# A fifth down-projection chunk as seven block products, and a mixer that divides its probabilities before turning them

## The diff under test

The list SEVEN gets chunk 8, so that chunks 7 and 8 are both done in seven products, with 16 slots in place of 15 for each layer. The high parts of the first eight chunks of inner rows get a buffer of their own, in the memory of the mixer's parameters (whose load moves behind the fifth weight chunk of the mixer and the end of the first layer), and the low parts are written over the inner rows themselves. Their splitting moves into the loop of gate and up products, every second step. In the mixer the probabilities are multiplied by the reciprocal of their sum on VectorE before they are turned; the turned reciprocals and what belonged to them are gone.

```diff
-SEVEN = (1, 3, 5, 7)
+SEVEN = (1, 3, 5, 7, 8)
...
+        h_hi = h_high[:, :].rearrange("p (g c) -> p g c", g=8)
+        h_lo = h_low[:, :].rearrange("p (g s) -> p g s", g=NG)
+        def hidden_high(g):
+            return h_hi[:, g, :] if g < 8 else hth[:, g - 8, :]
...
-            sp.dma_start(par[:, :], a["par1"]).then_inc(par_landed, 16)
...
+                if i == 4:
+                    sp.wait_ge(resid_done, 4)
+                    sp.dma_start(par[:, :], a["par1"]).then_inc(par_landed, 16)
...
                 pe.wait_ge(gu_read, NG * f + 20)
                 for g in range(ND):
-                    pe.wait_ge(ht_lo, ND * f + g + 1)
+                    pe.wait_ge(ht_lo, ND * f + max(g + 1, 8))
                     take(C_DN[f] + place(g))
                     if g in SEVEN:
                         seven(g)
...
-                pe.wait_ge(exp_done[i], 2 * h + 2)
+                if i:
+                    pe.wait_ge(exp_done[i], 2 * h + 2)
+                else:
+                    pe.wait_ge(probs_divided, 2 * h + 2)
...
-            def turn_rinv(pair):
-                pe.wait_ge(rinv_spread, pair + 1)
-                if pair >= 2:
-                    pe.wait_ge(a_done[0], pair - 1)
-                for t in range(NT):
-                    m = pe.transpose(ps[:, pair % 2, S + t * P:S + (t + 1) * P], rinv_wide[:, pair % 2, t, :, :].rearrange("p h d -> p (h d)"), ident)
-                m.then_inc(rinv_turned, 1)
...
                 def hidden_hi(g):
-                    if g >= HTS:
-                        act.wait_ge(chunk_used, C_DN[f] + last_of(g - HTS) + 1)
                     act.wait_ge(h_done, NG * f + 2 * g + 2)
-                    act.activation(hth[:, g % HTS, :], h_sb[:, 2 * g:2 * g + 2, :].rearrange("p g s -> p (g s)"), ACT.Copy).then_inc(ht_hi, 1)
+                    act.activation(hidden_high(g), h_sb[:, 2 * g:2 * g + 2, :].rearrange("p g s -> p (g s)"), ACT.Copy).then_inc(ht_hi, 1)
+                def looped_hi(j, back):
+                    act.wait_ge(h_done, NG * f + 4 * j - 2 * back + 2)
+                    act.activation(h_hi[:, bass.ds(2 * j - back, 1), :].rearrange("p g c -> p (g c)"),
+                                   h_sb[:, bass.ds(4 * j - 2 * back, 2), :].rearrange("p g s -> p (g s)"), ACT.Copy).then_inc(ht_hi, 1)
...
                         silu(j, i)
-                for g in range(HTS):
-                    hidden_hi(g)
+                        if i % 2 == 0:
+                            looped_hi(j, i // 2 + 1)
...
                 input_sums_hi(0)
+                hidden_hi(10)
                 for g in range(ND - 1):
-                    if g + HTS < ND:
-                        hidden_hi(g + HTS)
                     if g in SEVEN:
                         hi(C_DN[f] + place(g) + RING)
                         if g < SEVEN[-1]:
...
+                def looped_lo(j, back):
+                    dve.wait_ge(ht_hi, ND * f + 2 * j + back - 2)
+                    if back == 1:
+                        dve.wait_ge(s_sum, 4 * NS * f + 4 * j)
+                    pair = bass.ds(4 * j - 2 * back, 2)
+                    dve.tensor_tensor(h_lo[:, pair, :].rearrange("p g s -> p (g s)"), h_sb[:, pair, :].rearrange("p g s -> p (g s)"),
+                                      h_hi[:, bass.ds(2 * j - back, 1), :].rearrange("p g c -> p (g c)").bitcast(F32), ALU.subtract).then_inc(ht_lo, 1)
...
+                def then_sums(slot):
+                    for j in range(1, NS):
+                        if place(SEVEN[j]) == slot + 1:
+                            weight_sums(dve, f, j)
                 input_sums_lo(0)
-                weight_sums(dve, f, 1)
+                then_sums(RING - 1)
+                hidden_lo(10)
                 for g in range(ND - 2):
                     if g in SEVEN:
                         lo(C_DN[f] + place(g) + RING)
-                    if g + HTS < ND:
-                        hidden_lo(g + HTS)
+                        then_sums(place(g) + RING)
                     if g in SEVEN[:-1]:
                         input_sums_lo(SEVEN.index(g) + 1)
                     if g == SEVEN[-1] + 1:
                         products_out()
                     if g < ND - 3:
                         lo(C_DN[f] + last_of(g) + RING)
-                    if g in SEVEN[:-2]:
-                        weight_sums(dve, f, SEVEN.index(g) + 2)
+                        then_sums(last_of(g) + RING)
+                if SEVEN[-1] == ND - 3:
+                    products_out()
...
+            def divide(h):
+                dve.wait_ge(exp_done[0], 2 * h + 2)
+                dve.reciprocal(rinv[:, h, :], sums[:, h, :]).then_inc(rinv_ready[0], 1)
+                dve.wait_ge(rinv_ready[0], h + 1)
+                for t in range(NT):
+                    p = probs1[:, h % 2, COL[t]:COL[t] + KEYS[t]]
+                    dve.tensor_scalar(p, p, rinv[:, h, t:t + 1], None, ALU.mult).then_inc(probs_divided, 1)
...
+            for h in range(3, H1):
+                shares(h)
+                if h == 6:
+                    outputs_lo(0)
                 if h == H1 - 1:
                     dve.wait_ge(chunk_used, C_WIN + 8)
                     dve.tensor_scalar(u_sb[:, 1, :], ps[:, 3, :], rstd[:, 1:2], None, ALU.mult).then_inc(u_ready, 1)
-                if h >= 1:
-                    probs_out(0, h - 1, 6 + (h - 1) % 2)
-                if h % 2 == 0 and h >= 2:
-                    rinv_of(h // 2 - 1)
-                if h in (4, 6):
-                    divided(h // 2 - 2)
-            outputs_lo(0)
-            rinv_of(3)
+                divide(h)
+                turned(h - 1)
```

More of the change, by code:

```diff
@@ L168, in build @@
         hth = sb("hth", [P, HTS, BANK], F32R)
+        with nc.sbuf_tensor("more_sums", [P, HTS, BANK], F32) as more_sums:
+            pass
         htl = sb("htl", [P, HTS, BANK], F32R)
         gains = sb("gains", [P, 4, D])
+        with nc.sbuf_tensor("h_high", [P, PA_N], F32R) as h_high:
+            pass
         par = sb("par", [P, PA_N])
+        with nc.sbuf_tensor("h_low", [P, NG * S], F32R) as h_low:
+            pass
         work = sb("work", [P, 7700])
@@ L213, in build @@
         s_sums = XN[:, :, :].rearrange("p t n -> p (t n)").rearrange("p (j n) -> p j n", j=4)
-        sums_hi = [xt[:, 2 * j:2 * j + 2, 0, :] for j in range(NS)]
-        sums_lo = [xt[:, 2 * j:2 * j + 2, 1, :] for j in range(NS)]
+        s_sums_of = [s_sums[:, j, :] for j in range(4)] + [more_sums[:, 2, :]]
+        sums_hi = [xt[:, 2 * j:2 * j + 2, 0, :] for j in range(4)] + [htl[:, 0, :].rearrange("p (k s) -> p k s", k=2)]
+        sums_lo = [xt[:, 2 * j:2 * j + 2, 1, :] for j in range(4)] + [htl[:, 1, :].rearrange("p (k s) -> p k s", k=2)]
+        h_hi = h_high[:, :].rearrange("p (g c) -> p g c", g=8)
+        h_lo = h_low[:, :].rearrange("p (g s) -> p g s", g=NG)
+        def hidden_high(g):
+            return h_hi[:, g, :] if g < 8 else hth[:, g - 8, :]
         part_sum = view(work, NG * S, BANK)
         qkn = XN[:, :, :].rearrange("p t (n c) -> p n t c", n=2)
-        attn1 = view(XN[:, 0, :], 0, 1024, "p (k s) -> p k s", k=4)
-        rinv_rows = view(XN[:, 1, :], 0, 512, "p (b s) -> p b s", b=2)
-        rinv_wide = view(XN[:, 1, :], 512, 512, "p (b t h d) -> p b t h d", b=2, t=NT, h=2)
         sq = view(work, 0, 2048, "p (n t c) -> p n t c", n=2, t=NT)
@@ L311, in build @@
         rinv_ready, a_done = [sem(f"rinv_ready_{i}") for i in range(3)], [sem(f"a_done_{i}") for i in range(3)]
-        rinv_spread, rinv_turned, rinv_row = sem("rinv_spread"), sem("rinv_turned"), sem("rinv_row")
+        probs_divided = sem("probs_divided")
         at_psum, at_hi, at_lo = sem("at_psum"), sem("at_hi"), sem("at_lo")
@@ L703, in given @@
                         col = (k * NT + t) * P
-                        return hth[:, g % HTS, col:col + P], htl[:, g % HTS, col:col + P]
+                        return hidden_high(g)[:, col:col + P], h_lo[:, 2 * g + k, t * P:(t + 1) * P]
                     def summed(i):
@@ L732, in down @@
                         m = three(ps[:, DOWN + 2 * nb + t, :],
-                                  hth[:, g % HTS, col:col + P], htl[:, g % HTS, col:col + P],
+                                  hidden_high(g)[:, col:col + P], h_lo[:, 2 * g + k, t * P:(t + 1) * P],
                                   wh[:, w], wl[:, w], g == 0 and k == 0, g == ND - 1 and k == 1)
@@ L824, in values1 @@
                 if pair >= 2:
-                    pe.wait_ge(a_done[0], pair - 1)
+                    pe.wait_ge(at_lo, 1)
                 heads = [(slice(DH1 * i, DH1 * (i + 1)), i, slice(DH1 * (2 * pair + i), DH1 * (2 * pair + i + 1))) for i in range(2)]
@@ L849, in _ @@
                         values1((h - 3) // 2)
-                        turn_rinv((h - 3) // 2)
                     u_step(h + 1)
@@ L861, in _ @@
                             m.then_inc(d_psum, 1)
-                    turn_rinv(2)
                 if h >= 2:
@@ L884, in _ @@
             values1(H1 // 2 - 1)
```

(73 more changed lines are left out.)

## The computation

```python
def swiglu_ffn(x, w_gate, w_up, w_down):          # 1024 -> 2816 -> 1024
    return (jax.nn.silu(x @ w_gate) * (x @ w_up)) @ w_down
...
x = x + 0.5 * swiglu_ffn(rmsnorm(x, ffn1_norm), ...)
x = x + hybrid_mixer(rmsnorm(x, mix_norm), ...)
x = x + 0.5 * swiglu_ffn(rmsnorm(x, ffn2_norm), ...)
...
# in the mixer, 8 heads of 64: banded attention
p = jax.nn.softmax(s, axis=-1)
return jnp.einsum('bhqk,bkhd->bqhd', p.astype(vb.dtype), vb)
```

## The kernel as it stood

| | |
|---|---|
| median of 3 runs | 703.39 us (703.12 to 704.21) |
| the profiled execution | 703.74 us, its span 701.9 us |
| PE (TensorE matmul) busy | 692.2 us, 99% of the span, 3716 matmuls |
| DVE (VectorE) busy | 529.3 us, 75% |
| ACT (ScalarE) busy | 397.4 us, 57% |
| POOL (GpSimd) busy | 98.2 us, 14% |
| mean granted TensorE clock | 0.997 of full speed |
| share of PE in the chain of waits that ended last | 97% |

### Profiler output for the unedited kernel

How to read it: one execution, slowest core, us unless ns; L and a number is a source line. 1 busy time by engine, 2 the same in 40 slices (tenths; PEclk the granted TensorE clock), 3 DMA queues, 4 the chain that set the end, 5 groups by cost and what they waited for, 6 DMA issues and landing times.

```text
span 701.9 us, 9837 instructions
## 1 busy us (share of the span) xinstructions
PE 692.2 (99%) x3716; PEld 590.1 (84%) x3716; DVE 529.3 (75%) x774; ACT 397.4 (57%) x536; POOL 98.2 (14%) x72
## 2 busy tenths in 40 slices
PE   8999999999999999999999999999999999999995
PEld 7888888888888788888888888888888888888884
DVE  6797779989876556876679989976762747898756
ACT  6865545576377656644555566487444625576441
POOL 0022204000001300022205000000007072140002
PEclk9999999999999999999999999999999999999998
DMA  9987552348465334754552438564763273543001
GB/s 342 359 347 262 197 194 98 142 154 322 138 263 202 120 99 150 261 181 180 183 197 102 176 122 329 210 252 169 239 242 115 82 285 134 170 161 130 1 1 60
DMA packets 21109, 129.34 MB, mean 184 GB/s; under 512 B 2504, under 2 KB 3664, under 8 KB 6864
## 3 DMA queue, kind: packets, MB, share of 16 engines
q1 hardware_dynamic: 19728, 127.51, 49.7%
q10 hardware_dynamic: 1344, 1.34, 0.6%
HBM read 127.79 MB, written 1.06 MB: 184 GB/s over the span
## 4 chain that ended last, share of the span: by engine, by line
PE 97%; DVE 1%; DMA 1%; ACT 0%; SPq 0%; issue 0%; POOL 0%; POOLq 0%; DVEq 0%
PE ps L502 24%; PE ps L467 16%; PE ps L469 15%; PE ps L468 15%; PE ps L508 13%; PE ps L487 1%; PE ps L762 1%; DMA raw<-in_first 1%; PE ps L661 1%; PE ps L1114 1%; PE ps L933 1%; PE ps L521 1%; PE ps L491 1%; PE ps L817 1%; PE ps L818 1%; PE ps L819 1%
## 5 line engine op out<-in xcount | busy, mean ns | idle before, releaser
L1671 DVE TENSOR_TENSOR wlo<-raw,whi 128x2048 fp32r<-128x2048 f32 (+1 forms) x77 | 173.7, 2267 | 23.9 <-ACT whi L1191 23.7
L1191 ACT ACTIVATE whi<-raw 128x2048 fp32r<-128x2048 f32 (+1 forms) x86 | 161.3, 1879 | 40.5 <-PE ps L469 37.3
L502 PE MATMUL ps<-xt,whi 128*128 128x512 f32 x752 | 180.1, 391 | 0.0
L502 PEld LDWEIGHTS ps<-xt,whi 128*128 128x128 f32 x752 | 138.1, 188 | 26.7
L467 PE MATMUL ps<-whi,xt 128*128 128x512 f32 (+2 forms) x340 | 135.0, 397 | 0.1
L469 PE MATMUL ps<-whi,xt 128*128 128x512 f32 (+2 forms) x340 | 130.1, 383 | 0.0
L468 PE MATMUL ps<-wlo,xt 128*128 128x512 f32 (+2 forms) x340 | 129.9, 382 | 0.0
L508 PEld LDWEIGHTS ps<-xt,wlo 128*128 128x128 f32 x752 | 96.4, 191 | 3.7
L508 PE MATMUL ps<-xt,wlo 128*128 128x256 f32 x752 | 97.5, 283 | 0.0
L1594 POOL TENSOR_TENSOR wlo<-raw,whi 128x2048 fp32r<-128x2048 f32 (+1 forms) x9 | 41.0, 4558 | 290.1 <-ACT whi L1191 290.1
L1754 DVE TENSOR_TENSOR wlo<-raw,whi 128x2048 fp32r<-128x2048 f32 x32 | 75.7, 2366 | 1.2
(11 more groups left out here) (259 smaller groups left out, 776.8 us busy)
## 6 DMA issues: line engine op xcount, KB each, us to landing
raw<-in_gu SPq DMA_DIRECT2D x41, 1024.0 KB, 4.8
raw<-in_dn SPq DMA_DIRECT2D x22, 1024.0 KB, 4.7
raw<-in_win SPq DMA_DIRECT2D x8, 1024.0 KB, 4.8
raw<-in_fqk SPq DMA_DIRECT2D x8, 1024.0 KB, 4.8
raw<-in_wout SPq DMA_DIRECT2D x4, 1024.0 KB, 5.4
raw<-in_fg SPq DMA_DIRECT2D x4, 1024.0 KB, 7.3
raw<-in_fv SPq DMA_DIRECT2D x4, 1024.0 KB, 4.7
raw<-in_fo SPq DMA_DIRECT2D x4, 1024.0 KB, 4.8
```

The lines of the kernel that those rows point to most:

```text
L502: return pe.matmul(ps[:, banks[u], :], wh[:, k * S + u * P:k * S + (u + 1) * P], x, start=k == 0, stop=k == KD - 1)
L1191: act.activation(whi[:, c % RING, w], raw[:, c % RING, w], ACT.Copy).then_inc(hi_ready, 1)
L1671: dve.tensor_tensor(wlo[:, c % RING, w], raw[:, c % RING, w], whi[:, c % RING, w].bitcast(F32), ALU.subtract).then_inc(lo_ready, 1)
```

## Measured

Run time went up by 1.6%.

The changed kernel takes 715.06 us (median of 4 runs, 714.38 to 716.18) against 703.77 us of the kernel before beside it: a ratio of 1.0159, 95% interval 1.014 to 1.0177. It is 11.3 us slower. The profiled execution took 714.38 us, with a span of 712.6 us against 701.9 us.

The account below looks back on a forecast made before the run. TensorE was taken to bound every stretch the change touches. Minus 1.5 us in the mixer plus 0.6 us net over both feed-forward layers gave 0.9 us less, 702.5 us, range 701.2 to 703.6.

Parts of the forecast that it names:

- the division precedes the mixer's turning by a few tenths: In the mixer: VectorE's division of the probabilities is done a few tenths of a us before TensorE turns them.
- the splitting of the inner rows: Under the gate products of the layers: splitting inner rows adds 0.7 us of VectorE every second step, in idle time.
- The stall at chunk 8: In each layer: small parts of chunk 8's input sums take 5.0 to 5.1 us against 4.1; TensorE stands about 1.0 us.
- The transposes' price: In the mixer: the eight transposes of the reciprocals go, 0.37 us a pair, 1.5 us saved in all.
- The feed-forward layers: Both layers: three matmuls fewer save 0.68 us each, the stall costs about 1.0 us each; net plus 0.6 us over both.
- The load of the mixer's parameters: Issued when the first layer ends near 187 us and needed at 225 us, so counted as holding.
- The strongest way to slower: Mixer's turning waits 0.3 us a head for its division, layers stall 2 us each: about 705 us; chance of slower 0.05.

## Looking back

### Why the prediction was wrong

The change gives one more of each down projection's 11 chunks to a seven-product scheme (three matmuls saved per layer), moves the splitting of the inner rows, and divides the mixer's probabilities on VectorE before TensorE turns them. The forecast was 702.5 us, 1.3 us below the 703.8 measured beside it; the kernel took 715.1 us, 11.3 us more.

- **The step that failed: "the division precedes the mixer's turning by a few tenths".** This is the main cause. The division is a VectorE multiply from SBUF to SBUF, and wherever it met one of GpSimd's long instructions, the two weight remainders that GpSimd makes for the mixer, it was not done before GpSimd was. Two divisions met such an instruction of 4.5 us and took 3.5 and 3.1 us in place of 0.55; TensorE stood still for 3.3 and 2.0 us, and ran for 3.5 us at a granted clock of 0.53 behind the first wait. With the mixer's half alone the kernel took 711.67 us, 8.2 us more than before. With that half alone and GpSimd's two instructions cut to 8 columns it took 703.51 us, the time of before (703.49). With the same GpSimd work cut in eight pieces, the full change fell from 715.06 to 710.10 us. Before, GpSimd's two instructions were there too (at 225.70 and 233.37 us), but VectorE's work beside them read PSUM, or was a reciprocal of a few columns, and nothing was stretched.
- The page "SBUF — State Buffer" of the Trainium skill (section "SBUF: two separate sides") states the rule: VectorE and GpSimd share a pair of SBUF ports that is locked, not divided; whichever starts first keeps it for its whole instruction. On VectorE's side this holds for two-port modes, and for two SBUF operands against a GpSimd instruction that reads SBUF; the same page (section "Who interferes with whom") counts tensor_scalar, the form of the division, among the operations that can enter a two-port mode. The trace agrees: the two multiplies of a division end 0.35 us after GpSimd's end, both times. It also agrees on the order of start: GpSimd's sum of 128 columns takes 2.59 us, in place of 0.46 for the next one of the same shape, where VectorE's remainder had begun 0.02 us before it.
- **The same hold-up, missed a second time: the splitting of the inner rows was to cost 0.7 us of VectorE every second step, "where it has idle time", and GpSimd's new order had no term at all.** The 0.7 us held. But GpSimd makes the input sums of the new chunk (chunk 8) first, which pushes its weight sums for chunk 1 back by 11 us; there they stretch three VectorE instructions from 3.4 us together to 7.8 us, shortly before the low parts of chunk 1's input sums, which VectorE makes, are due on TensorE. The margin there had been 0.9 us. TensorE waited 1.0 us at chunk 1 of each layer. With GpSimd's order put back, and VectorE's and ScalarE's order at chunk 8 changed as well, neither of the layers' waits was left and the kernel took 710.28 us, with all the splitting kept.
- **The stall at chunk 8, the new one, came in the forecast place and near the forecast size**: about 1.0 us per layer forecast, for chunks 7 and 8 stand back to back and the low parts of the second's input sums come behind a weight remainder on VectorE; 1.08 us of waiting measured, 1.24 us lost from matmul to matmul. The chain that ended last began one weight slot earlier than forecast: VectorE came from the remainder of slot 13 (168.61 us) straight to that of slot 14, whose high part was ready at 170.6 us, before VectorE was done with slot 13's at about 170.9. The two ways lie 0.2 us apart here, so the size nearly came out although the last chain was another.
- **The transposes' price was too high**: the forecast took 0.37 us for each pair of transposes of the reciprocals, their share of the chain of waits, where a pair removed was worth 0.17 to 0.28 us, about 0.85 us for the four. At the first pair the next product starts 0.31 us after the last values' products even without the transposes, and 0.51 us with them. Together with gaps of 0.1 to 0.3 us that the tighter chain brought, the 1.5 us expected of the mixer were nothing, even with GpSimd out of the way.
- **The feed-forward layers** cost 3.7 us with the mixer left as it was (707.11 us). The trace gives 1.14 and 1.24 us lost less 0.68 saved, 1.7 us for each, where the forecast had 0.6 us net for both together. With the mixer's 8.2 us, where 1.5 us less was forecast, that is 11.9, against 11.3 measured together.
- **The load of the mixer's parameters**, moved behind the first layer's end, was forecast to be in time, and it was: it was issued at 190.35 us and took 8.1 us, and no wait on it shows before its first use at 227 us.
- The strongest way to slower was named with 705 us: waits of 0.3 us a head in the mixer and 2 us in each layer. By its own terms it adds up to 706.9 us (702.5, plus 2.4 for eight heads, plus 1 for each layer). It had the places, but no mechanism by which a 0.55 us operation takes 3.5 us, and so even this sum stays 8 us short of the 715.1 measured, and slower was given a chance of 0.05.

### What to carry to other kernels

Before an operation of VectorE is put on TensorE's path, look at what GpSimd does in that stretch: an SBUF-to-SBUF operation can wait for GpSimd's whole instruction, so its price there can be its own time plus GpSimd's longest. A trace tells this ahead of any change: look for instances of one VectorE line that take several times its usual duration and hold them against GpSimd's timeline. And price a TensorE instruction that is to be removed by the distance between its neighbours' starts with and without it, not by its share of the chain.

### What the runs showed of the hardware

- A wait of TensorE can cost more than its length: after 3.28 us (full change) the granted clock was 0.53 for 3.5 us, after 3.28 and 2.59 us (mixer's half alone) 0.62 and 0.54 over 3.7 us each. The length of the wait alone does not tell: with the layers' order changed the clock stayed at 1.00 behind a wait of 3.28 us and was 0.56 behind one of 2.59 us, and behind 2.04 us (full change) it stayed at 1.00.
- GpSimd's remainder of 2048 columns takes 4.53 us as one instruction and 5.68 us as eight, about 0.16 us for each further one; part of that may be waiting for VectorE, which no run separates.
- A multiply that waited for GpSimd shows as a long instruction (3.47 us for two), not as idle time ahead of it: in the stretch from 229.0 to 232.4 us VectorE counts as busy for all 3.40 us, and it does not look held up in a table of waits.
